# A decoder block with expert retrieval: the next group's front beside this group's selection, in buffers of its own

## The chip, the cores and the metric

The kernel runs on one core of a Trainium2 chip. The metric is the device time of one execution in microseconds (us), lower is better. The engines are named PE (TensorE, matmul), VectorE (DVE in rows), ScalarE (ACT), POOL (GpSimd) and SP (SyncE, which here only issues DMAs).

## The reference

One layer on x of 1024 tokens by 1024 channels, float32:

```python
proj = hn @ w_in                                  # 5888 columns; hn = rms_norm(x)
att  = sliding_window_attention(q_a, k_a, v_a, att_sinks)     # window 128
ret  = silu(g_r) * head_norm(chunkwise_retention(q_r, k_r, v_r))
h    = x + (sigmoid(gate_a) * (att @ w_att) + sigmoid(gate_r) * (ret @ w_ret)) @ w_out
# PEER: 8 heads, two sets of 128 keys, 16 of 128*128 experts for each head and token
v1, i1 = top_k(q1 @ sub_keys_1.T, 16); v2, i2 = top_k(q2 @ sub_keys_2.T, 16)
top, pick = top_k(v1[:, None] + v2[None, :], 16)              # of the 256 sums
gate = softmax(top); index = i1 * 128 + i2                    # of those picked
coef = gate * gelu(hf @ expert_u[index])                      # hf = rms_norm(h)
out  = rms_norm(h + sum(coef * expert_v[index]))
```

## The kernel before

The tokens are 8 tiles of 128, and two tiles are a group (4 groups). Each group goes through a **front**: mixers, projections, and the selection of experts. A list of stages written out by hand sets the front's order. `EARLY` (line 40) holds 67 stages: norm, the projections A0, A1, QR, KR, V, G, WA, GA, GR, WR, WO, attention ("heads", "score", "turn", "mix") and retention ("rheads", "rscore", "rmix", "retT"), the second norm with "hT", and the selection for the first head or two ("query", "keys", "top", "pick", "index"). `LATE` (line 55) holds 35: the other queries and keys first, then top, pick and index of heads 1 to 7, and two "turnidx" (the indices turned to one slot a partition). query is a projection and keys a small matmul on PE; top and pick find the sixteen largest on VectorE, and index works out the experts' numbers there.

After a group's front come its experts. A **u unit** (256 in all, 32 a tile) gathers four times 128 rows of `peer_u` (0.5 MB each, line 559, from POOL) and VectorE forms four dot products with `hn_now` (line 1371). A **v unit** gathers four times 128 rows of `peer_v` and PE adds them, weighted by `zcoef`, into `vsum` (line 795). Both kinds use one ring of 10 row buffers, and a gather is issued when the row ten gathers back has been used. Tiles 3, 4 and 5 have no v units: their coefficients are scattered over all experts ("split", "scat", line 1414 to 1416 and 766, stored in `c_dram`), and from u unit 211 on PE multiplies them with the whole of `peer_v` ("dense", line 777). `load_dense` (line 495) starts once the last turnidx is done.

`program()` (line 94) sets one order for all engines. It walks through the u units with v units in between and hangs front stages on u units; `spread_units(stages, first, end)` spreads them evenly over the units from first to end. Each engine then executes its part of this list in order, with semaphores between them, so a wait on an engine holds everything behind it in the list. The index of a tile's head n must be there before POOL issues the u units 4n to 4n+3 of the tile.

The front's matmul results go through 4 PSUM banks in the order of the list. Weights come in 21 chunks of 2 MB a group (A1: 1 MB) through two buffers: SP issues a chunk once PE has used the chunk two before (line 486), and the first two of a group once PE has done the last queries of the group before (line 489). `x` is loaded to `xh`, the norm writes `hn`, and WO adds its result onto `xh`, which becomes h.

`scores` and `cands` of the selection lie in the same memory as `v_r` and `g_r` (V's and G's results) of the mixers:

```python
scores = vg[:, :, :, :].rearrange(...)            # line 362
act.wait_ge(dve_made, dve_count(g - 1, ("index", None, PH - 1), "index"))   # line 861, ahead of V of the next group
```

"place" (line 1377) copies the turned coefficients of 8 v units onto a diagonal in `zcoef`, room for 16 units, and clears those before.

Of the kernel before, what the change touches and what calls it, by code (L numbers as in the profile page):

```python
# [9 lines left out]
ACT = mybir.ActivationFunctionType  # L10
# [65 lines left out]
QN = 4  # L76
NU = SLOTS // QN
LAG = 3
FIRST_1 = 23
EARLY_FROM = 9  # L80
LATE_AHEAD = 20
LATE_INTO = 12


# [9 lines left out]
def program():  # L94
# [31 lines left out]
    spread([("front", 0, s) for s in LATE[12:]], 0, 22)  # L126
    for g in range(1, GROUPS):
        u0 = 2 * g * NU
        spread_units([("front", g, s) for s in EARLY], u0 - 2 * NU + (FIRST_1 if g == 1 else EARLY_FROM), u0 - LATE_AHEAD)
        spread_units([("front", g, s) for s in LATE], u0 - LATE_AHEAD, u0 + LATE_INTO)  # L130
    for t in DENSE:
        u0 = (t + 1) * NU
# [13 lines left out]
    for p, (kind, tile, i) in enumerate(units):  # L146
        out.append((kind, tile, i))
        if kind == "u":
            if i == 16 and tile + 1 < TILES:
                out.append(("fetch", tile + 1, 0))  # L150
            if i == NU - 1:
                if tile + 1 < TILES:
                    out.append(("load", tile + 1, 0))
                out.append(("gelu", tile, 0))
            elif i == 0 and tile:
                out.append(("coef", tile - 1, 0))
        else:
            if i % 8 == 0 and i < 24:
                out.append(("place", tile, i // 8 + 1))
            n = ROWED.index(tile)  # L160
            if i == NU - 1:
                out.append(("sum", tile, 0))
            elif i == 1 and n:
                out.append(("scale", ROWED[n - 1], 0))
            elif i == 3 and n:
                out.append(("store", ROWED[n - 1], 0))
            elif i == 20:
                out.append(("hfetch", tile, 0))
        if p == before[7]:
# [92 lines left out]
def build_block(nc, x, norm_mix, w_in, att_sinks, w_att, w_ret, w_out, norm_ffn, w_query, keys1, keys2,  # L262
                peer_u, peer_v, norm_final, const_table, rot_table, mask_table, out, h_dram, hn_dram, c_dram):
    with ExitStack() as ctx:
# [3 lines left out]
        def sem(name):  # L268
# [12 lines left out]
        keyT = sb("keyT", [P, 2, P])  # L281
        eps_t = sb("eps_t", [P, 1])
        rows = sb("rows", [P, RING, D])
        zcoef = sb("zcoef", [P, 4, 16, 32])
        dump = sb("dump", [P, CW], mybir.dt.bfloat16)
        small = sb("small", [P, 128])
        top_v = sb("top_v", [P, GT, 2, TOPK])
# [19 lines left out]
        keys_f = sb("keys_f", [P, 2, P])  # L307


        SIZES = dict(wbuf=WBUFS * KD * CW, rot=GT * T_ALL, xh=GT * D, actT=KD * GT * P, qa=GT * 512, ka=GT * P,  # L310
                     va=(GT + 1) * P, kTa=(GT + 1) * P, probs=HEADS * 2 * P, probsT=HEADS * 2 * P, spare=512,
                     attT=4 * GT * P, qk_m=GT * D, vg=2 * GT * D, state=4 * RV, retT_hn=2 * D, pqT=2 * GT * P)
# [7 lines left out]
        xh = in_arena("xh").rearrange("p (t d) -> p t d", t=GT)  # L320
# [33 lines left out]
        zdiag = zcoef[:, :, :, :].rearrange("p j i c -> p j (i c)")  # L354
        v_r, g_r = vg[:, 0], vg[:, 1]

        def retT(g):
            return retT_hn.rearrange("p (k t) -> p k t", k=KD)

        def hn(tile):  # L360
            return retT_hn.rearrange("p (t d) -> p t d", t=GT)[:, tile % GT]
        scores = vg[:, :, :, :].rearrange("p a b d -> p (a b d)").rearrange("p (t s k) -> p t s k", t=GT, s=2 * PH)
        cands = vg[:, :, :, :].rearrange("p a b d -> p (a b d)").rearrange("p (t h c) -> p t h c", t=GT, h=PH)

        def col(n, w=1):
            return small[:, n:n + w]
# [10 lines left out]
        set_up = sem("set_up")  # L377
        keys_turned = sem("keys_turned")
        keys_kept = sem("keys_kept")
        x_landed = [sem(f"x_landed{t}") for t in range(GT)]  # L380
        w_landed = [sem(f"w_landed{b}") for b in range(WBUFS)]
        filled = sem("filled")
# [85 lines left out]
        def _(sp):  # L468
            def loads(g):
                for t in range(GT):  # L470

                    tile = g * GT + t
                    if not is_first(g):
                        sp.wait_ge(stored[t], 32 * g)
                        sp.wait_ge(dve_made, dve_count(g - 1, ("KR", t, 0), "k"))
                    r0 = tile * P
                    sp.dma_start(xh[:, t], x[bass.ds(r0, P), :]).then_inc(x_landed[t], 16)
                    sp.dma_start(rot[:, t], rot_table[bass.ds(r0, P), :]).then_inc(x_landed[t], 16)
                    if is_first(g) and t == 0:
                        sp.dma_start(const[:], const_table).then_inc(consts_landed, 16)  # L480
                for n, (name, which, c0, cw) in enumerate(CHUNKS):
                    buffer, landed = chunk(name)

                    if n >= WBUFS:
                        last = LAST_USE[CHUNKS[n - WBUFS][0]]
                        sp.wait_ge(filled, fill_count(g, last, BANKS_OF[last[0]] - 1))
                    elif not is_first(g):
                        last = LAST_USE[CHUNKS[max(range(n, len(CHUNKS), WBUFS))][0]]
                        sp.wait_ge(filled, fill_count(g - 1, last, BANKS_OF[last[0]] - 1))
                    src = W_DRAM[which].rearrange("(k p) n -> p k n", p=P)[:, :, c0:c0 + cw]  # L490
                    dst = buffer.rearrange("p k n -> p (k n)")[:, 0:src.shape[1] * cw].rearrange(
                        "p (k n) -> p k n", n=cw)
                    sp.dma_start(dst, src).then_inc(landed, 16)
# [71 lines left out]
        def _(pe):  # L565
# [215 lines left out]
            def add_rows(tile, i):  # L781
                if i == 0:
                    if rowed(tile):
                        pe.wait_ge(vsum_read, rowed(tile))
                    else:
                        pe.wait_ge(keys_kept, 1)
                if i % 8 == 0:
                    pe.wait_ge(coef_placed, 4 * rowed(tile) + i // 8 + 1)
                for j in range(QN):
                    n = GATHER[("v", tile, i, j)]  # L790
                    pe.wait_ge(row_landed[n % RING], landed_in(n))
                for half in range(2):
                    for j in range(QN):
                        n = GATHER[("v", tile, i, j)]
                        last = pe.matmul(vsum[half][32 * j:32 * j + 32, :], zcoef[:, j, i % 16],  # L795
                                         rows[:, n % RING, half * CW:(half + 1) * CW],
                                         start=(i == 0), stop=(i == NU - 1))
                last.then_inc(used_pe, 1)
# [27 lines left out]
        def _(act):  # L826
# [14 lines left out]
            def front(g, stage):  # L841
                kind, t, n = stage
                toks = slice(t * P, t * P + P) if t is not None else None
                if kind == "norm":
# [12 lines left out]
                    act.activation(hn(tile), xh[:, t], ACT.Copy, scale=col(RSTD + t)).then_inc(act_made, 1)  # L857
                elif kind == "V":

                    if not is_first(g):  # L860
                        act.wait_ge(dve_made, dve_count(g - 1, ("index", None, PH - 1), "index"))
                    drain_to(g, stage, 0, v_r[:, t, n * CW:(n + 1) * CW])
                    act.sem_inc(act_made, 1)
                elif kind == "G":
                    drain_to(g, stage, 0, g_r[:, t, n * CW:(n + 1) * CW], ACT.Silu)
                    act.sem_inc(act_made, 1)
                elif kind == "heads":
# [72 lines left out]
                elif kind == "query":  # L940
# [12 lines left out]
            for kind, a, b in PROGRAM:  # L953
# [6 lines left out]
                elif kind == "coef":  # L960
# [5 lines left out]
                    else:  # L966
                        n = rowed(a)
                        if n >= 2:
                            act.wait_ge(coef_placed, 4 * (n - 1))
# [61 lines left out]
        def _(dve):  # L1031
# [41 lines left out]
            def front(g, stage):  # L1073
# [287 lines left out]
            for kind, a, b in PROGRAM:  # L1361
# [15 lines left out]
                elif kind == "place":  # L1377
                    if b == 0:
                        dve.wait_ge(coef_turned, a + 1)
                    n = rowed(a)  # L1380
                    if 4 * n + b >= 2:
                        dve.wait_ge(used_pe, 8 * (4 * n + b - 1))
                    at, new, old = 33 * 8 * (b % 2), 16 * (b // 2), 16 * (1 - b // 2)
                    coefs = coefT[:, n % 2].rearrange("p (j i) -> p j i", j=4)
                    dve.memset(zdiag[:, :, at + old:at + old + 33 * 7 + 1:33], 0.0)
                    dve.tensor_copy(zdiag[:, :, at + new:at + new + 33 * 7 + 1:33],
                                    coefs[:, :, 8 * b:8 * b + 8]).then_inc(coef_placed, 1)
# [81 lines left out]
```

## Time and profile before

| | us |
|---|---|
| median of 3 runs | 4033.61 (4028.83 to 4035.81) |
| the profiled execution | 4031.45 |
| its span | 4029.7 |
| PE busy | 2699.1 (67%) |
| VectorE busy | 2184.2 (54%) |
| POOL busy | 1603.7 (40%) |
| ScalarE busy | 394.4 (10%) |
| DMA | 1191.04 MB, mean 296 GB/s |

Busy time is the sum of an engine's instructions; the span is from the first to the last instruction of the profiled execution. An engine's share of the whole span is a mean over stretches of very different kinds, so the rows below go by stretch.

### The profile page before, as it was taken

To read this page: it belongs to the slowest core of one execution; us is meant where nothing else is said; L and a number is where in the kernel's file an instruction comes from. 1 tells how busy PE (TensorE), PEld (TensorE's weight loads), DVE (VectorE), ACT (ScalarE), POOL (GpSimd) and SP (SyncE) were. 2 spreads that over 40 slices of the span, in tenths; PEclk is the share of its full clock that TensorE was granted. 3 is DMA by queue.
4 is the path that set the end of the run, shared out by engine and by line. 5 is a ranking of instruction groups with operands and counts; after the bars stand their busy time and mean duration, and the time that the engine had idled before them with its cause. 6 is when DMAs were issued, how large, how long until landed. Compare 5 with 4: busy or idle time off the path is not lost.

```text
span 4029.7 us, 29493 instructions
## 1 busy us (share of the span) xinstructions
PE 2699.1 (67%) x9530; PEld 1528.8 (38%) x9530; DVE 2184.2 (54%) x5227; ACT 394.4 (10%) x841; POOL 1603.7 (40%) x1680
## 2 busy tenths in 40 slices
PE   8997008897512788753257888653234989999996
PEld 4545004444301344431034443441122656555553
DVE  2215984535697554558966545679864544333101
ACT  1211001201000121100011221110000000000000
POOL 0002332224554454456433434454344544444444
PEclk9999558998755899876568889785556999999998
DMA  4236665579986899899668788897589999999987
GB/s 149 102 135 248 233 215 208 209 252 344 390 312 235 303 369 358 335 371 378 239 234 318 292 296 301 348 369 288 212 311 341 354 354 376 369 363 366 349 301 295
DMA packets 389289, 1191.04 MB, mean 296 GB/s; under 512 B 30416, under 2 KB 84688, under 8 KB 384016
## 3 DMA queue, kind: packets, MB, share of 16 engines
q0 software_dynamic: 240080, 873.84, 58.5%
q1 hardware_dynamic: 140848, 272.84, 18.6%
q10 hardware_dynamic: 8208, 42.47, 2.6%
q8 instruction: 77, 1.26, 0.1%
q14 instruction: 76, 0.62, 0.0%
HBM read 1151.29 MB, written 37.75 MB: 295 GB/s over the span
## 4 chain that ended last, share of the span: by engine, by line
PE 48%; DVE 28%; DMA 14%; issue 5%; POOL 3%; ACT 2%; DVEq 0%; SPq 0%; ACTq 0%; POOLq 0%
PE work L573 22%; PE work L777 12%; DVE rows L1371 11%; DMA rows<-in_peer_v,indexT 8%; DMA rows<-in_peer_u,index_of 6%; PE vsum L795 6%; POOL rows L559 3%; PE work L738 2%; PE work L766 2%; DVE one_a L1414 2%; PE work L567 2%; DVE arena L1048 1%; DVE one_b L1416 1%; DVE arena L1329 1%; DVE arena L1321 1%
## 5 line engine op out<-in xcount | busy, mean ns | idle before, releaser
L559 POOL DMA_INDIRECT rows<-in_peer_u,index_of x1024 | 988.5, 965 | 1973.6 <-DVE dots L1371 706.5
L1371 DVE CUSTOM_DVE_ANT_0 rows<-rows,hn_now 128x1024 f32<-128x1024 f32 x1024 | 1201.7, 1219 | 272.7 <-DMA rows<-in_peer_u,index_of 243.7
L573 PE MATMUL work<-arena 128*128 128x512 f32 (+1 forms) x2176 | 976.2, 606 | 71.0 <-issue 40.7
L559 POOL DMA_INDIRECT rows<-in_peer_v,indexT x640 | 608.1, 950 | 434.2 <-PE vsum L795 205.2
L777 PE MATMUL work<-arena 128*128 128x512 f32 x1536 | 689.4, 606 | 29.3 <-DMA arena<-c_dram 29.3
L795 PE MATMUL vsum<-rows,zcoef 128*32 128x512 f32 x2560 | 408.7, 769 | 370.4 <-DMA rows<-in_peer_v,indexT 370.4
L573 PEld LDWEIGHTS work<-arena 128*128 128x128 f32 x2176 | 425.5, 200 | 584.5 <-issue 573.5
L777 PEld LDWEIGHTS work<-arena 128*128 128x128 f32 x1536 | 477.3, 315 | 254.6 <-issue 62.7
L766 PE MATMUL work<-one_b,one_a 128*128 128x128 f32 x768 | 171.6, 393 | 447.7 <-DVE one_b L1416 447.7
L1426 DVE TENSOR_TENSOR arena<-work,arena 128x512 f32<-128x512 f32 x96 | 66.4, 692 | 587.6 <-PE work L777 587.6
L766 PEld LDWEIGHTS work<-one_b,one_a 128*128 128x128 f32 x768 | 148.3, 287 | 495.7 <-DVE one_b L1416 493.3
L795 PEld LDWEIGHTS vsum<-rows,zcoef 128*32 128x32 f32 x2560 | 83.6, 129 | 600.8 <-issue 597.0
L837 ACT ACTIVATE arena<-work 128x512 f32<-128x512 f32 (+1 forms) x256 | 150.3, 587 | 1216.0 <-PE work L573 490.6
L738 PE MATMUL work<-arena 128*128 128x256 f32 x1024 | 240.8, 396 | 9.7 <-issue 6.5
L738 PEld LDWEIGHTS work<-arena 128*128 128x128 f32 x1024 | 202.0, 200 | 54.7 <-issue 22.1
L567 PE MATMUL work<-const,arena 128*128 128x128 f32 x488 | 83.0, 328 | 135.7 <-ACT arena L857 83.6
L1414 DVE TENSOR_SCALAR one_a<-const,keys_f,dots 128x128 f32<-128x128 f32 x384 | 108.7, 355 | 69.3 <-PE work L766 62.0
L567 PEld LDWEIGHTS work<-const,arena 128*128 128x128 f32 x488 | 71.3, 171 | 167.8 <-ACT arena L857 78.5
L567 PE MATMUL work<-const,index_f 128*128 128x128 f32 x8 | 2.2, 368 | 188.4 <-DVEq L1348 188.4
L837 ACT ACTIVATE stage_c<-work 128x512 f32<-128x512 f32 x96 | 57.3, 597 | 540.7 <-PE work L766 480.7
L1260 DVE TENSOR_TENSOR arena<-work,arena 128x512 f32<-128x512 f32 x16 | 11.1, 692 | 164.4 <-PE work L573 164.4
L1371 DVE DVE_READ_ACCUMULATOR2_ANT dots<- 128x1 f32 x1024 | 85.4, 83 | 0.0
(155 smaller groups left out, 1399.6 us busy)
## 6 DMA issues: line engine op xcount, KB each, us to landing
arena<-in_w_in SPq DMA_DIRECT2D x44, 2048.0 KB, 10.8
arena<-in_peer_v SPq DMA_DIRECT2D x16, 4096.0 KB, 16.0
arena<-in_peer_w_query SPq DMA_DIRECT2D x16, 2048.0 KB, 20.1
c_dram<-stage_c ACTq DMA_DIRECT2D x24, 1024.0 KB, 6.8
arena<-c_dram SPq DMA_DIRECT2D x48, 512.0 KB, 31.3
arena<-in_w_ret_branch SPq DMA_DIRECT2D x8, 2048.0 KB, 10.4
arena<-in_w_out SPq DMA_DIRECT2D x8, 2048.0 KB, 11.6
rows<-in_peer_u,index_of POOLq DMA_INDIRECT x1024, 6.6
```

The source lines that it names most:

```text
L559: pool.indirect_dma_start(rows[:, n % RING], None, table, bass.IndirectOffsetOnAxis(ap=places, axis=0),).then_inc(row_landed[n % RING], 16)
L567: return pe.transpose(dst, src, ident)
L573: last = pe.matmul(bank[:, 0:cw], lhs[:, k], weights[:, k, c0:c0 + cw], start=(k == 0), stop=(k == steps - 1))
L738: last = pe.matmul(bank[:, half * 256:(half + 1) * 256], w[:, k, c0:c0 + P], actT[:, k], start=(k == 0), stop=(k == KD - 1))
L766: last = pe.matmul(bank[:, j * P:(j + 1) * P], one_a[:, j], one_b[:, j], start=True, stop=True)
L777: last = pe.matmul(bank[:, :], by_key[:, :, b], slab[:, bg % 2, b, half * CW:(half + 1) * CW], start=(b == 0), stop=(b == BG - 1))
L795: last = pe.matmul(vsum[half][32 * j:32 * j + 32, :], zcoef[:, j, i % 16], rows[:, n % RING, half * CW:(half + 1) * CW], start=(i == 0), s ...
L837: act.activation(dst, src, func).then_inc(act_step, 1)
L1048: ins = dve.match_replace(values, top[:, 0:8], values, LOWEST)
L1371: dve.tensor_tensor_reduce(out=rows[:, n % RING], in0=rows[:, n % RING], in1=hn_now[:], scale=1.0, scalar=0.0, op0=ALU.mult, op1=ALU.add, ...
L1414: dve.tensor_scalar(one_a[:, j], iota, keys_f[:, 0, token:token + 1], dots[:, a % 2, token:token + 1], ALU.is_equal, ALU.mult)
L1426: dve.tensor_tensor(part_acc, bank[:, :], part_acc, ALU.add).then_inc(dve_step, 1)
```

## The change

It does five things.

1. `scores` and `cands` get a buffer of their own in the arena (4096 floats a partition), and V's wait at line 861 for the last index of the group before goes. In its place "keys" of head 0 waits for that index.
2. `xh` as a buffer goes (2048 floats); it now is `g_r`. `x` is loaded into `hn`, where the norm works in place, with `v_r` taking its squares. For the residual x is read again from memory into `g_r`, after retT has used G's result, ahead of the chunk WO0 on SP; "WO" waits for it (`x_again`).
3. `zcoef` shrinks from 16 units to 8 (1024 floats less); place goes by 4 units and there are 8 a tile instead of 4.
4. EARLY of group g goes from u0 - 84 to u0 - 36 (u0 is the group's first u unit; group 1 from unit 2); before, from u0 - 55 to u0 - 20 (group 1 from unit 23 to 44).
5. LATE of group g goes from u0 - 36 to u0 + 12; before, from u0 - 20 to u0 + 12.

```diff
-FIRST_1 = 23
-EARLY_FROM = 9
-LATE_AHEAD = 20
+EARLY_AHEAD = 84
+LATE_AHEAD = 36
 LATE_INTO = 12
...
-        spread_units([("front", g, s) for s in EARLY], u0 - 2 * NU + (FIRST_1 if g == 1 else EARLY_FROM), u0 - LATE_AHEAD)
+        spread_units([("front", g, s) for s in EARLY], max(2, u0 - EARLY_AHEAD), u0 - LATE_AHEAD)
...
-            if i % 8 == 0 and i < 24:
-                out.append(("place", tile, i // 8 + 1))
+            if i % 4 == 0 and i < 28:
+                out.append(("place", tile, i // 4 + 1))
...
-        zcoef = sb("zcoef", [P, 4, 16, 32])
+        zcoef = sb("zcoef", [P, 4, 8, 32])
...
+        xh = g_r
...
-        scores = vg[:, :, :, :].rearrange("p a b d -> p (a b d)").rearrange("p (t s k) -> p t s k", t=GT, s=2 * PH)
+        scores = in_arena("scores").rearrange("p (t s k) -> p t s k", t=GT, s=2 * PH)
...
+                        sp.wait_ge(filled, fill_count(g - 1, ("hT", t, 0), 1))
                         sp.wait_ge(dve_made, dve_count(g - 1, ("KR", t, 0), "k"))
...
-                    sp.dma_start(xh[:, t], x[bass.ds(r0, P), :]).then_inc(x_landed[t], 16)
+                    sp.dma_start(hn(tile), x[bass.ds(r0, P), :]).then_inc(x_landed[t], 16)
...
+                    if name == "WO0":
+                        for t in range(GT):
+                            sp.wait_ge(filled, fill_count(g, ("retT", t, 0), 1))
+                            sp.dma_start(xh[:, t], x[bass.ds((g * GT + t) * P, P), :]).then_inc(x_again[t], 16)
...
-                        act.wait_ge(stored[t], 32 * g)
-                        act.wait_ge(hn_loaded, 1)
-                    act.activation(hn(tile), xh[:, t], ACT.Square, accum_out=col(SS + t)).then_inc(act_step, 1)
+                        act.wait_ge(filled, fill_count(g - 1, ("rmix", GT - 1, 0), 3))
+                    act.activation(v_r[:, t], hn(tile), ACT.Square, accum_out=col(SS + t)).then_inc(act_step, 1)
...
-                    if not is_first(g):
-                        act.wait_ge(dve_made, dve_count(g - 1, ("index", None, PH - 1), "index"))
                     drain_to(g, stage, 0, v_r[:, t, n * CW:(n + 1) * CW])
...
+                    if g:
+                        act.wait_ge(stored[t], 32 * g)
                     drain_to(g, stage, 0, g_r[:, t, n * CW:(n + 1) * CW], ACT.Silu)
...
+                    if n == 0 and g:
+                        act.wait_ge(dve_made, dve_count(g - 1, ("index", None, PH - 1), "index"))
                     drain_to(g, stage, 0, scores[:, :, 2 * n:2 * n + 2, :],
...
+                    if n == 0:
+                        dve.wait_ge(x_again[t], 16 * (g + 1))
...
-                    if 4 * n + b >= 2:
-                        dve.wait_ge(used_pe, 8 * (4 * n + b - 1))
+                    if 8 * n + b >= 2:
+                        dve.wait_ge(used_pe, 4 * (8 * n + b - 1))
```

How the order moves, at two places. On VectorE, in the selection of group 0 that is left for the u units (L1295 to L1302 is "pick", L1371 a u unit's sums), before:

```order
L1295 TENSOR_TENSOR arena<-top_v 128x256 x2
L1044 MAX pick_v<-arena 128x8 x2
L1046 MAX_INDEX pick_i<-pick_v,arena 128x8 x2
L1048 MATCH_REPLACE arena<-pick_v,arena 128x256 x2
L1050 MAX pick_v<-arena 128x8 x2
L1052 MAX_INDEX pick_i<-pick_v,arena 128x8 x2
L1302 TENSOR_TENSOR expg<-pick_v 128x32
L1371 ISA rows,dots<-rows,hn_now 128x1024
L1371 ISA dots 128x1
```

and in the changed kernel (the same pick is L1305 to L1312; L1131 to L1141 is A1 of group 1):

```order
L1305 TENSOR_TENSOR arena<-top_v 128x256 x2
L1052 MAX pick_v<-arena 128x8 x2
L1054 MAX_INDEX pick_i<-pick_v,arena 128x8 x2
L1056 MATCH_REPLACE arena<-pick_v,arena 128x256 x2
L1058 MAX pick_v<-arena 128x8 x2
L1060 MAX_INDEX pick_i<-pick_v,arena 128x8 x2
L1312 TENSOR_TENSOR expg<-pick_v 128x32
L1131 TENSOR_TENSOR arena<-work,arena 128x2x8
L1132 TENSOR_TENSOR arena<-work,arena 128x2x8
L1133 COPY arena<-work 128x2x48
L1138 COPY arena<-work 128x128
```

A result of PE for group 1 is now taken up between two steps of group 0's selection; before, only u units stood there.

On PE, from the last query of group 0 (16 matmuls of 128x256) to the first projections of group 1, before:

```order
L738 MATMUL work<-arena 128x256 x16
L750 MATMUL work<-keyT,arena 128x128 x4
L567 MATMUL work<-const,index_f 128x128 x2
L567 MATMUL work<-const,arena 128x128 x16
L573 MATMUL work<-arena 128x512 x16
```

and in the changed kernel:

```order
L746 MATMUL work<-arena 128x256 x16
L758 MATMUL work<-keyT,arena 128x128 x4
L575 MATMUL work<-const,arena 128x128 x16
L581 MATMUL work<-arena 128x512 x16
L581 MATMUL work<-arena 128x256 x16
```

The two turns of the index (`index_f`, "turnidx", which follow the last index of group 0) no longer stand ahead of group 1's norm and A0 on PE.

## Rows read from the trace of the kernel before

**Rows 1.** The page: busy time; then 40 slices, in tenths busy and GB/s.
```profile
PE 2699.1 (67%) x9530; PEld 1528.8 (38%) x9530; DVE 2184.2 (54%) x5227; ACT 394.4 (10%) x841; POOL 1603.7 (40%) x1680
...
PE   8997008897512788753257888653234989999996
...
DVE  2215984535697554558966545679864544333101
...
DMA  4236665579986899899668788897589999999987
GB/s 149 102 135 248 233 215 208 209 252 344 390 312 235 303 369 358 335 371 378 239 234 318 292 296 301 348 369 288 212 311 341 354 354 376 369 363 366 349 301 295
```

**Rows 2.** Busy time in ten stretches.
```profile
core 0: us, PE busy (x) PEld busy (x) DVE busy (x) ACT busy (x) POOL busy (x), PEclk, DMA share, GB/s
...
353.00:575.00 222.00, 31.77 (x157) 26.81 (x155) 197.99 (x600) 9.00 (x19) 84.68 (x87) 0.58 0.69 241
575.00:957.00 382.00, 310.55 (x938) 155.86 (x939) 171.69 (x321) 59.33 (x139) 104.72 (x108) 0.89 0.65 237
957.00:1277.00 320.00, 116.62 (x550) 61.74 (x548) 258.44 (x737) 16.62 (x29) 176.39 (x185) 0.64 0.92 345
1277.00:1690.00 413.00, 332.36 (x1109) 159.77 (x1110) 215.65 (x396) 66.90 (x152) 176.17 (x184) 0.89 0.85 317
1690.00:2053.00 363.00, 130.00 (x625) 75.43 (x624) 283.76 (x795) 24.09 (x41) 191.61 (x200) 0.66 0.88 331
2053.00:2538.00 485.00, 386.18 (x1363) 200.32 (x1362) 268.55 (x557) 81.41 (x177) 181.12 (x188) 0.88 0.80 292
2538.00:2981.00 443.00, 195.70 (x946) 136.21 (x944) 358.98 (x1014) 43.13 (x74) 202.02 (x207) 0.65 0.77 291
2981.00:3102.00 121.00, 42.13 (x184) 28.05 (x184) 65.95 (x143) 8.96 (x15) 56.82 (x58) 0.56 0.95 363
3102.00:4030.00 928.00, 835.79 (x2658) 510.89 (x2658) 281.53 (x476) 18.25 (x44) 416.00 (x442) 0.95 0.94 347
```

**Rows 3.** The same stretches, instructions of L1371 alone (8 a u unit).
```profile
353.00:575.00 222.00, 94.52 (x164) 0.58 0.69 241
575.00:957.00 382.00, 107.36 (x184) 0.89 0.65 237
957.00:1277.00 320.00, 142.42 (x240) 0.64 0.92 345
1277.00:1690.00 413.00, 145.63 (x248) 0.89 0.85 317
```

**Rows 4.** Waits from 575 to 957: us in total, times, longest.
```profile
PE work L567 <- DVEq L1348: 188.4, 1, 188.4
```

**Rows 5.** Busy time in three short stretches (columns of rows 2).
```profile
1014.00:1088.00 74.00, 41.42 (x194) 25.11 (x193) 44.27 (x99) 4.78 (x8) 43.93 (x48) 0.76 1.01 387
1263.00:1391.00 128.00, 75.78 (x237) 38.58 (x238) 77.43 (x185) 15.28 (x34) 45.06 (x48) 0.74 0.70 256
1391.00:1481.00 90.00, 83.88 (x312) 39.35 (x310) 47.00 (x77) 17.73 (x46) 46.87 (x48) 0.96 0.97 372
```

**Rows 6.** Timeline at QR of group 2: start, us, what, idle before it.
```profile
1333.87 9.44 PE L573 MATMUL work<-arena 128*128 128x512 f32 x16 [11.59 <-issue]
...
1343.36 0.42 DVE L1150 TENSOR_TENSOR arena<-work,arena 128x256 f32<-128x256 f32 x1 [17.75 <-PE work L573]
```

**Rows 7.** Groups of lines; L493's landing times; its issue for group 1 (timeline).
```profile
L1386 DVE COPY zcoef<-coefT 128x32 f32<-128x32 f32 x20 | 3.4, 172 | 5.5 <-PE vsum L795 2.8 <-issue 1.2 <-DVE arena L1426 0.9
L1385 DVE MEMSET zcoef<- 128x32 f32 x20 | 1.7, 85 | 0.0
...
L951 ACT ACT_TABLE_LOAD x7 | 9.0, 1283 | 1.3 <-ACT arena L837 0.5 <-ACT stage_c L837 0.5
...
DMA to landing us min/median/max: 7.6/12.7/32.3
...
386.38 1.00 SPq L493 DMA_DIRECT2D arena<-in_w_in  x2
```

More of the change, by code:

```diff
@@ L307, in build_block @@
         keys_f = sb("keys_f", [P, 2, P])
-        SIZES = dict(wbuf=WBUFS * KD * CW, rot=GT * T_ALL, xh=GT * D, actT=KD * GT * P, qa=GT * 512, ka=GT * P,
+        SIZES = dict(wbuf=WBUFS * KD * CW, rot=GT * T_ALL, actT=KD * GT * P, qa=GT * 512, ka=GT * P,
                      va=(GT + 1) * P, kTa=(GT + 1) * P, probs=HEADS * 2 * P, probsT=HEADS * 2 * P, spare=512,
-                     attT=4 * GT * P, qk_m=GT * D, vg=2 * GT * D, state=4 * RV, retT_hn=2 * D, pqT=2 * GT * P)
+                     attT=4 * GT * P, qk_m=GT * D, vg=2 * GT * D, state=4 * RV, retT_hn=2 * D, pqT=2 * GT * P,
+                     scores=GT * 2 * PH * NKEY)
         arena = sb("arena", [P, sum(SIZES.values())])
@@ L319, in build_block @@
         rot = in_arena("rot").rearrange("p (t n) -> p t n", t=GT)
-        xh = in_arena("xh").rearrange("p (t d) -> p t d", t=GT)
         actT = in_arena("actT").rearrange("p (k t) -> p k t", k=KD)
@@ L361, in hn @@
             return retT_hn.rearrange("p (t d) -> p t d", t=GT)[:, tile % GT]
-        scores = vg[:, :, :, :].rearrange("p a b d -> p (a b d)").rearrange("p (t s k) -> p t s k", t=GT, s=2 * PH)
-        cands = vg[:, :, :, :].rearrange("p a b d -> p (a b d)").rearrange("p (t h c) -> p t h c", t=GT, h=PH)
+        scores = in_arena("scores").rearrange("p (t s k) -> p t s k", t=GT, s=2 * PH)
+        cands = in_arena("scores").rearrange("p (t h c) -> p t h c", t=GT, h=PH)
         def col(n, w=1):
@@ L379, in build_block @@
         keys_kept = sem("keys_kept")
+        x_again = [sem(f"x_again{t}") for t in range(GT)]
         x_landed = [sem(f"x_landed{t}") for t in range(GT)]
@@ L786, in add_rows @@
                         pe.wait_ge(keys_kept, 1)
-                if i % 8 == 0:
-                    pe.wait_ge(coef_placed, 4 * rowed(tile) + i // 8 + 1)
+                if i % 4 == 0:
+                    pe.wait_ge(coef_placed, 8 * rowed(tile) + i // 4 + 1)
                 for j in range(QN):
@@ L794, in add_rows @@
                         n = GATHER[("v", tile, i, j)]
-                        last = pe.matmul(vsum[half][32 * j:32 * j + 32, :], zcoef[:, j, i % 16],
+                        last = pe.matmul(vsum[half][32 * j:32 * j + 32, :], zcoef[:, j, i % 8],
                                          rows[:, n % RING, half * CW:(half + 1) * CW],
@@ L856, in front @@
                     act.wait_ge(dve_made, dve_count(g, stage, "rstd"))
-                    act.activation(hn(tile), xh[:, t], ACT.Copy, scale=col(RSTD + t)).then_inc(act_made, 1)
+                    act.activation(hn(tile), hn(tile), ACT.Copy, scale=col(RSTD + t)).then_inc(act_made, 1)
                 elif kind == "V":
-                    if not is_first(g):
-                        act.wait_ge(dve_made, dve_count(g - 1, ("index", None, PH - 1), "index"))
                     drain_to(g, stage, 0, v_r[:, t, n * CW:(n + 1) * CW])
@@ L968, in _ @@
                         if n >= 2:
-                            act.wait_ge(coef_placed, 4 * (n - 1))
+                            act.wait_ge(coef_placed, 8 * (n - 1))
                         act.activation(coefT[:, n % 2], bank[:, 0:P], ACT.Copy).then_inc(coef_turned, 1)
@@ L1380, in _ @@
                     n = rowed(a)
-                    if 4 * n + b >= 2:
-                        dve.wait_ge(used_pe, 8 * (4 * n + b - 1))
-                    at, new, old = 33 * 8 * (b % 2), 16 * (b // 2), 16 * (1 - b // 2)
+                    if 8 * n + b >= 2:
+                        dve.wait_ge(used_pe, 4 * (8 * n + b - 1))
+                    at, new = 33 * 4 * (b % 2), 8 * (b // 2)
+                    old = (new - 8) % 32
                     coefs = coefT[:, n % 2].rearrange("p (j i) -> p j i", j=4)
-                    dve.memset(zdiag[:, :, at + old:at + old + 33 * 7 + 1:33], 0.0)
-                    dve.tensor_copy(zdiag[:, :, at + new:at + new + 33 * 7 + 1:33],
-                                    coefs[:, :, 8 * b:8 * b + 8]).then_inc(coef_placed, 1)
+                    dve.memset(zdiag[:, :, at + old:at + old + 33 * 3 + 1:33], 0.0)
+                    dve.tensor_copy(zdiag[:, :, at + new:at + new + 33 * 3 + 1:33],
+                                    coefs[:, :, 4 * b:4 * b + 4]).then_inc(coef_placed, 1)
                 elif kind == "sum":
```

## The prediction

> **What bounds the kernel now.** I read the page first: the slices of the span, then its waits, then busy time by stretch, then two short stretches and one stall. The slices [rows 1] show no single bound. PE is at 9 in the last eight slices and swings between 0 and 8 before; VectorE swings the other way, and the DMA share swings too. So I cut the span where the work changes. EARLY is the front up to the first "index" of a group, mostly projections. LATE is the other seven heads' selection, mostly VectorE. A u unit is 8 records of L1371 (a sum and its read-out, four times), so the counts of [rows 3] give the units of a stretch.
>
> In [rows 2] the rows are in order: front of group 0; LATE 0; EARLY 1; LATE 1; EARLY 2; LATE 2; EARLY 3; LATE 3; the last scatters; the dense tail. In the EARLY stretches PE is busy 310.6 of 382, 332.4 of 413 and 386.2 of 485 us (0.81, 0.80, 0.80), VectorE about half. In LATE it is the reverse: VectorE 0.89, 0.81, 0.78, 0.81, PE 0.14 to 0.44. A unit costs 222/20.5 = 10.8 us in LATE 0 and 320/30 = 10.7 in LATE 1, but 382/23 = 16.6, 413/31 = 13.3 and 485/31 = 15.6 in EARLY (the last by the list, u 138 to 169). PE even stood 188.4 us in one wait of group 1 for the last index of group 0 [rows 4]. EARLY and LATE take turns, and each leaves the other's engine half idle. The tail from 3102 on is PE (835.8 of 928 us).
>
> The third bound is bytes. From 353 to 3102 the rates times the lengths of [rows 2] give 820 MB; the fastest long stretch moved 345 GB/s, the tail's fullest slices 364 to 376 [rows 1]. At 369 these bytes take 2222 of the 2749 us, so no overlap can give more than 527 us.
>
> The Trainium skill (Perfetto Trace Analysis, Optimization Strategy) says that where the most-contended engine changes over time, interleaving those regimes may help; these rows are such regimes.
>
> **The change, part by part.** It moves EARLY g+1 to 84 units before the group's first and LATE to 36 before: group 1 EARLY at u 2 to 28 (now 23 to 44), group 2 at 44 to 92 (73 to 108), group 3 at 108 to 156 (137 to 172); LATE at 28 to 76, 92 to 140, 156 to 204 (44 to 76, 108 to 140, 172 to 204). So EARLY 1 lies beside LATE 0, and the first 32 units of EARLY 2 and 3 beside LATE 1 and 2. Nothing from u 204 moves, and the tail needs the last turnidx, so I leave 3102 to the end as it is.
>
> (i) u 0 to 43.5, now 353 to 957: 604 us. PE work 31.8 + 310.6 = 342 us and VectorE work 198.0 + 171.7 less the 15.5 units that come after (15.5 x 4 x 1.15 us, 71) = 299 now stand in u 0 to 28. How well do two engines overlap? Time over the sum of PE and VectorE busy is 382/482 = 0.79 in EARLY 1, 128/153 = 0.84 where LATE 1 meets EARLY 2, and 90/131 = 0.69 in the best piece with real work on both [rows 5]. Bounds: 342/0.81 = 422 us (PE at its best share) and 641 x 0.84 = 538. I take the best piece, 641 x 0.69 = 442: it holds projections beside u units with PE the fuller of the two, as u 0 to 28 will (342 against 299). The 15.5 units after that hold little front; [rows 5] has 8.1 units in 74 us, so 141 us. Sum 583: a gain of **21** (bounds +41 and -75).
>
> (ii) 957 to 1690, 61 units, 733 us. Bytes: 345 x 0.320 + 317 x 0.413 = 241 MB, and 1 MB for x again. PE 449 and VectorE 474 us of work, spread over twice the length. Then bytes come first. At the 345 GB/s that LATE 1 moved with VectorE at 0.81: 702 us, a gain of **31** (at 369: 656, +77).
>
> (iii) 1690 to 2538, 64 units, 848 us, 263 MB. With the scatters' matmuls and VectorE work in it I take LATE 2's 331 GB/s: 794, a gain of **54** (at 369: 713, +135).
>
> (iv) 2538 to 3102, 44 units, 564 us. Only queries and keys move ahead; VectorE keeps its 359 us of 443 at 0.81. The thinner spread of the same work is worth up to 425/0.81 = 525, 39 us, and as little as 0. I take **15**, since the scatters' VectorE work stays.
>
> What it costs:
> - 20 more place steps (x20 to x40): 0.085 + 0.172 us each [rows 7], 5 us. Their wait on PE asks for the v unit before, as now.
> - x again: 8 loads of 0.5 MB ahead of WO0 on SP's queue. They wait for retT, which PE has passed before GR1, and WO0 waits for GR1 anyway. So the queue stands no longer. WO on VectorE waits for them several projections later: 0 beyond the bytes above, bounds 0 and 25 us (half a landing of 12.7 for each of four groups).
> - First weights of group 1: SP issued them at 386.38 [rows 7], when query 7 was done. That was 190 us early; now A0 is at u 3, some 35 us after 353. Landing takes 12.7 us (7.6 to 32.3): 10 us, bounds 0 and 32. VectorE, and behind it the gathers, waits there too. In groups 2 and 3 three units of some 11 us lie between query 7 and A0, just past the 32.3.
> - ScalarE's tables: "pick" asks for Exp amid Silu, Sigmoid and Sqrt. A load is 1.283 us; 7 of 32 picks had one [rows 7]. 21 picks now lie in EARLY, up to two loads each, 54 us of an engine that is 10% busy [rows 1], behind which "index" waits: 10 us, bounds 0 and 54.
> - The new waits for rmix, the stored h and the last index look back a stage or more: 0. If the index were late, keys, and behind it all of ScalarE, would stand.
>
> The other way, the stall at 1333.87 goes: weights that PE (11.6) and VectorE (17.8) awaited [rows 6], as QR follows A0 at 13 stages in 7 units; after, 11 in 8. What is late next is VectorE's "top" and "pick" between PE's stages. It is counted in (ii).
>
> Sum: 21 + 31 + 54 + 15 - 25 = 96 us. The profiled execution took 4031.45 us (span 4029.7), the median of the runs shown is 4033.61, so nothing is to be added: **3935 us**.
>
> **A rule that speaks against it.** In EARLY the granted clock was 0.89, in LATE 0.64 to 0.66 with PE at 0.36 [rows 2], that is a mix of 2.4 and 1.2 GHz. Thinner PE work may be granted less. The Trainium skill (TensorE: Matmul & The Clock Gate, What's actually happening) says the default state is throttled and activity releases the throttle; these rows agree. It is rival D.
>
> **The rivals.**
> - A, slower: the waits add up. Each engine takes its queue in order; a projection late on PE holds VectorE's sums, these hold the ring of ten rows, and the ring holds the v rows that PE needs. For it: where LATE 1 and EARLY 2 meet, 128 us held 75.8 of PE and 77.4 of VectorE [rows 5]. Against it: the QR weights caused part of that, and the piece at 1391 ran at 0.69. With 0.84 throughout: (i) 538 + 141 = 679, -75; (ii) 923 x 0.84 = 775, -42; (iii) 1068 x 0.84 = 897, -49; (iv) +15, costs -25: 4207 us. For (i) alone it decides from (604 - 141)/641 = 0.72.
> - B, nearly nothing: (ii) and (iii) keep their mean rates of 329 and 309 GB/s, because gathers wait for the ring and not for bytes. For it: [rows 5] moved 256 GB/s where both engines worked. Gain 21 + 15 - 25 = 11: 4020.
> - C, more: bytes at 369 GB/s and PE at 0.81 in (i): 41 + 77 + 135 + 39 - 25 = 267, 3764. For it: 387 GB/s in the light piece.
> - D: EARLY 1 at 0.64 for 0.89: PE 310.6 x 0.89/0.64 + 31.8 = 464, /0.81 = 573, + 141 = 714, -110; (ii) and (iii) stay byte-bound. 4031 + 110 - 31 - 54 - 15 + 25 = 4066. Against it: PE's share in u 0 to 28 is no lower than in EARLY now.
>
> **How the numbers follow.** Forecast 0.61 (3850 to 4000), A 0.10, B 0.15 (half within 0.2% of now), C 0.10, D 0.04. 0.2%, about 8 us, is what a measurement of this kernel can tell from no change. Slower is A and D, 0.14; same half of B, 0.08; faster the rest, 0.78. The range takes in the forecast and B whole and the nearer part of C: 3850 to 4035, leaving out A, D and some 0.06 of C.
>
> **What would show it.** Right: u 28 at about 353 + 442; the first dense matmul near 3006 instead of 3102; no wait of 188 us for the index; granted clock in the middle between 0.75 and 0.85; DMA share above 0.9 from 1000 to 2500; the tail 928 us long. Wrong: VectorE's idle time before PE's results growing by over 100 us, or A0 of group 1 waiting for weights by over 30, or a tail of another length.

## The result and the profile after

The changed kernel (its line numbers are some ten higher: L1371 is now L1381, L573 is L581) takes 3817.59 us (median of 4 runs, 3816.27 to 3825.29), the one before 4031.22 on the same chip. The ratio is 0.9473, with a 95% interval of 0.9457 to 0.949: 213 us less. The forecast was 3935 within 3850 to 4035, so the direction was right, but the gain was put at less than half of what it is, and the time lies outside the range. Two kernels below had one execution far from their others (5974.75 us in e10, 14810.25 in e9), and their times leave it out.

The page's slices of the changed kernel (PE, VectorE, DMA share, GB/s), to be laid beside [rows 1]:

```profile
PE   7998788855676865567578756332447899998996
...
DVE  2215777575888556579775676888763443333101
...
DMA  4345765899898999998879989877799999999987
GB/s 154 110 143 211 255 229 190 301 352 360 313 353 309 366 406 370 386 351 330 308 258 365 370 335 377 330 282 295 267 352 342 353 376 377 367 360 347 353 309 293
```

PE's zeros are gone and VectorE no longer swings against it. The swing that is left is after slice 25, where only LATE 3 and scatters remain. Busy time in stretches that end at about the same u units as those of [rows 2] (unit 44, 105, 168, 213, end), columns as there. The first two lines together are stretch (i); they part at 789, where VectorE began the sums of unit 28 (its first L1381 after EARLY 1's last step started at 789.05):

```profile
353.00:789.00 436.00, 358.19 (x1132) 202.30 (x1132) 312.18 (x852) 75.77 (x168) 113.17 (x117) 0.89 0.70 253
789.00:901.00 112.00, 56.05 (x257) 38.98 (x257) 76.54 (x135) 8.59 (x14) 71.70 (x77) 0.74 0.98 372
...
901.00:1581.00 680.00, 454.64 (x1622) 224.56 (x1622) 474.82 (x1137) 84.76 (x181) 350.50 (x366) 0.80 0.94 355
1581.00:2354.00 773.00, 511.16 (x1959) 272.78 (x1960) 548.18 (x1352) 105.95 (x218) 378.07 (x391) 0.80 0.90 339
2354.00:2896.00 542.00, 203.33 (x911) 127.96 (x911) 413.59 (x1112) 45.30 (x77) 262.59 (x268) 0.59 0.84 314
2896.00:3823.00 927.00, 833.26 (x2657) 510.10 (x2655) 283.00 (x492) 18.26 (x44) 416.26 (x442) 0.96 0.94 346
```

The same for the sums' line alone (8 records a u unit), which shows that the stretches hold nearly the units of before:

```profile
353.00:789.00 436.00, 129.10 (x222) 0.89 0.70 253
789.00:901.00 112.00, 76.20 (x128) 0.74 0.98 372
...
901.00:1581.00 680.00, 289.03 (x487) 0.80 0.94 355
1581.00:2354.00 773.00, 300.53 (x509) 0.80 0.90 339
2354.00:2896.00 542.00, 209.84 (x358) 0.59 0.84 314
```

Beside the forecast, in us:

| stretch | before | forecast | measured |
|---|---|---|---|
| (i) u 0 to 28 | | 442 | 436 |
| (i) the rest, to u 44 | | 141 | 112 |
| (i) whole | 604 | 583 | 548 |
| (ii) | 733 | 702 | 680 |
| (iii) | 848 | 794 | 773 |
| (iv) | 564 | 549 | 542 |
| tail | 928 | 928 | 927 |
| costs apart | | 25 | 0 |

The misses are 6 + 29 + 22 + 21 + 7 + 1 + 25 = 111 us, and 3935 - 111 = 3824 is the profiled execution (3825.29) to within 1.3 us.

Busy time on VectorE did not change (474 and 474 us in (ii)), its idle time did. The seven largest waits of VectorE for the front's and the scatters' matmuls in the changed kernel (us in total, times, longest):

```profile
DVE arena L1268 <- PE work L581: 111.0, 16, 19.2
DVE arena L1280 <- PE work L581: 61.4, 14, 8.2
DVE one_a L1425 <- PE work L774: 47.4, 22, 5.5
DVE arena L1173 <- PE work L631: 37.0, 4, 29.0
DVE arena L1114 <- PE work L581: 34.2, 7, 10.6
DVE arena L1158 <- PE work L581: 27.4, 6, 7.2
DVE arena L1219 <- PE work L676: 26.0, 7, 8.1
```

and in e1_memory_only, below, which has the same code in the order of before:

```profile
DVE arena L1268 <- PE work L581: 166.8, 15, 22.6
DVE arena L1158 <- PE work L581: 90.4, 16, 17.2
DVE arena L1280 <- PE work L581: 73.9, 14, 12.7
DVE arena L1173 <- PE work L631: 72.3, 10, 28.9
DVE one_a L1425 <- PE work L774: 59.2, 24, 9.7
DVE arena L1114 <- PE work L581: 44.8, 7, 10.9
DVE arena L1219 <- PE work L676: 41.4, 7, 7.7
```

549 us against 344 is 204 us less. VectorE's busy time is the same in both (2186.9 and 2187.8 us), so its idle time had to fall by what the span lost, 209 us; what the lists add is where it fell. The other waits nearly cancel: for gathers (L1381) it waited 41 us more (247.8, now 288.5), for ScalarE at L1263 and L1228 48 us less (156.2, now 108.4). L1268 is WR and L1158 QR and KR: projections VectorE stood and waited for. Now it does the other group's selection or more u units in that time.

### The profile page after: what moved, and what is told of

Read it like the earlier page. It is cut to its first block, busy times and chain, and to the rows that moved or that the text cites. A ratio compares the mean times of both kernels' runs of the same rounds, so it can differ in the third digit from the quotient of the medians.

```text
span 3823.5 us, 29560 instructions
## 1 busy us (share of the span) xinstructions
PE 2734.9 (72%) x9530; PEld 1549.3 (41%) x9530; DVE 2187.8 (57%) x5267; ACT 404.6 (11%) x849; POOL 1604.0 (42%) x1680
## 4 chain that ended last, share of the span: by engine, by line
PE 42%; DVE 28%; DMA 18%; issue 5%; POOL 4%; ACT 2%; DVEq 0%; SPq 0%; ACTq 0%; POOLq 0%
PE work L581 16%; PE work L785 12%; DVE rows L1381 11%; DMA rows<-in_peer_v,indexT 10%; DMA rows<-in_peer_u,index_of 7%; PE vsum L803 6%; POOL rows L567 4%; PE work L746 3%; PE work L774 2%; DVE one_a L1425 2%; DVE arena L1056 1%; PE work L575 1%; DVE one_b L1427 1%; DVE arena L1339 1%; DVE arena L1331 1%
## 5 line engine op out<-in xcount | busy, mean ns | idle before, releaser
L1381 DVE CUSTOM_DVE_ANT_0 rows<-rows,hn_now 128x1024 f32<-128x1024 f32 x1024 | 1203.5, 1217 | 318.6 <-DMA rows<-in_peer_u,index_of 288.5
L581 PE MATMUL work<-arena 128*128 128x512 f32 (+1 forms) x2176 | 972.6, 604 | 51.2 <-DVEq L1178 20.4
L581 PEld LDWEIGHTS work<-arena 128*128 128x128 f32 x2176 | 424.0, 199 | 570.3 <-issue 537.5
L1381 DVE DVE_READ_ACCUMULATOR2_ANT dots<- 128x1 f32 x1024 | 84.1, 82 | 0.0
L1268 DVE TENSOR_TENSOR arena<-work,arena 128x512 f32<-128x512 f32 x16 | 11.1, 692 | 111.0 <-PE work L581 111.0
L1427 DVE TENSOR_TENSOR one_b<-const,keys_f 128x512 f32<-128x512 f32 x96 | 65.5, 682 | 0.0
```

What stands on the lines that cost most here:

```text
L581: last = pe.matmul(bank[:, 0:cw], lhs[:, k], weights[:, k, c0:c0 + cw], start=(k == 0), stop=(k == steps - 1))
L1381: dve.tensor_tensor_reduce(out=rows[:, n % RING], in0=rows[:, n % RING], in1=hn_now[:], scale=1.0, scalar=0.0, op0=ALU.mult, op1=ALU.add, ...
L1427: dve.tensor_tensor(one_b[:], iota.unsqueeze(1).to_broadcast([P, 4, P]), keys_f[:, 1, 4 * b:4 * b + 4].unsqueeze(2).to_broadcast([P, 4, P] ...
```

## The experiments

Each kernel ran beside the one before on the same chip; ratios are to that one, with 95% intervals.

**Do the buffers alone do anything?** e1_memory_only keeps the changed kernel's memory, waits, place steps and second read of x, with the order of before:

```diff
-        spread_units([("front", g, s) for s in EARLY], max(2, u0 - EARLY_AHEAD), u0 - LATE_AHEAD)
-        spread_units([("front", g, s) for s in LATE], u0 - LATE_AHEAD, u0 + LATE_INTO)
+        spread_units([("front", g, s) for s in EARLY], u0 - 2 * NU + (23 if g == 1 else 9), u0 - 20)
+        spread_units([("front", g, s) for s in LATE], u0 - 20, u0 + LATE_INTO)
```

> The changed kernel's buffers, waits, second read of x and 4-unit place steps, with the order of before (EARLY of group 1 at u 23 to 44, of groups 2 and 3 from u0 - 55 to u0 - 20, LATE from u0 - 20). Theory (the time comes from EARLY of the next group standing beside LATE of this one, the buffers only allow it): 4031 plus 5 for the place steps and up to 12 for the 4 MB read again, so 4031 to 4048. Rival (the dropped wait of V for the last index, or a lighter load of x before the norm, gives a good part by itself): under 3960.

4035.71 us, ratio 1.0007 (0.9994 to 1.002). In the order of before, the buffers and the dropped wait give nothing and cost nothing that can be measured. The gain comes with the order, which they make possible.

**Is the second read of x paid for?** e4_x_once:

```diff
-                            sp.wait_ge(filled, fill_count(g, ("retT", t, 0), 1))
-                            sp.dma_start(xh[:, t], x[bass.ds((g * GT + t) * P, P), :]).then_inc(x_again[t], 16)
...
-                    if n == 0:
-                        dve.wait_ge(x_again[t], 16 * (g + 1))
```

> The changed kernel without the second read of x and its wait; WO adds onto what is left in the buffer, so the residual x is left out of h. It measures what the 4.2 MB cost. If bytes bind where they are read: 4.2 MB at 355 GB/s, 12 us less, 3806. If they are hidden: 3818 within 4.

3818.83 us, ratio 0.9471 (0.9455 to 0.9488), against 3817.59 and 0.9473: the second read costs nothing that can be measured. (This kernel leaves the residual x out of h.)

**Is the gain made group by group?** e2_group1_only:

```diff
+        if g == 1:
             spread_units([("front", g, s) for s in EARLY], max(2, u0 - EARLY_AHEAD), u0 - LATE_AHEAD)
             spread_units([("front", g, s) for s in LATE], u0 - LATE_AHEAD, u0 + LATE_INTO)
+        else:
+            spread_units([("front", g, s) for s in EARLY], u0 - 2 * NU + 9, u0 - 20)
+            spread_units([("front", g, s) for s in LATE], u0 - 20, u0 + LATE_INTO)
```

> The changed kernel with only group 1 moved ahead (EARLY 1 at u 2 to 28, LATE 1 at u 28 to 76), groups 2 and 3 placed as before. Theory (each meeting of EARLY and LATE pays for itself): the first 43.5 u units keep their gain of about 58 us, some 10 more from the thinner LATE 1: 3955 to 3975. Rival (the gain is one of the whole pipeline, for instance a rate of bytes that only holds when all groups are moved): under 30 us of gain, over 4000.

3919.98 us, ratio 0.9722 (0.9705 to 0.9739): more than both expected, some 112 us of the 213. Its trace has the first 44 units as in the changed kernel, and then LATE 1 over 48 units with no EARLY 2 beside it yet:

```profile
902.00:1176.00 274.00, 58.72 (x265) 12.14 (x265) 246.45 (x685) 10.28 (x18) 177.01 (x184) 0.56 0.96 364
```

Its sums of L1385 there are 240 records, 30 units, which took 320 us in [rows 2, 3]. So these units gained 46 us with no EARLY beside them, and VectorE's busy share went from 0.81 to 0.90. The top, pick and index stages of LATE 1 now stand over some 31 units instead of 21, and its queries lie ahead of this stretch, with 58 us of PE's and 12 us of VectorE's work; the run does not part the two. I had given the thinner LATE 10 us.

**Side by side, or thinner?** e10_early_crowded moves EARLY onto LATE but keeps both as dense as before (first two lines); e3_ahead_74_20 stretches EARLY as well and leaves LATE (the rest).

```diff
+        spread_units([("front", g, s) for s in EARLY], max(2, u0 - 73), u0 - (40 if g == 1 else 38))
+        spread_units([("front", g, s) for s in LATE], u0 - 20, u0 + LATE_INTO)
...
-EARLY_AHEAD = 84
+EARLY_AHEAD = 74
-LATE_AHEAD = 36
+LATE_AHEAD = 20
```

> LATE where it stood before (u0 - 20 to u0 + 12) and EARLY as short as before (35 units, group 1 in 22), only moved onto LATE: EARLY 1 at u 2 to 24, EARLY 2 at 55 to 90, EARLY 3 at 119 to 154. Against e1_memory_only it changes the place of EARLY and nothing of its pace. Theory (standing side by side is what pays): 3880 to 3920. Rival (what pays is that the work of a unit gets thinner, EARLY over 48 units and LATE over 48; side by side without that, each waits for the other, as in the two shifted runs that lost): 3980 to 4050.

> EARLY from u0 - 74 to u0 - 20, LATE from u0 - 20 as before: EARLY g+1 still stands beside all of LATE g's VectorE work, but that lies in 21 units, not 31. Theory (the pooled work of PE and VectorE in a unit sets its time, so crowding VectorE's part costs): 3840 to 3900. Rival (the pace of EARLY alone counts, as thinner projections never wait for their weights; 54 units are thinner than 48): 3820 or less.

e10: 3953.61 us, ratio 0.9815 (0.9795 to 0.9835), between the two theories. e3: 3869.8 us, ratio 0.9601 (0.9585 to 0.9618), as the theory had it. In a chain from e1: side by side at the same pace 82 us (4035.7 to 3953.6), EARLY thinner 84 (to 3869.8), LATE thinner and EARLY shorter again 52 (to 3817.6). The three steps aren't clean of each other, since EARLY's length also sets how much of it LATE meets. In this chain side by side alone is a little over a third. The seven waits above are 408 us in e10's trace; these three carry 266 of them:

```profile
DVE arena L1268 <- PE work L581: 147.3, 15, 22.9
DVE arena L1280 <- PE work L581: 70.9, 12, 12.5
...
DVE arena L1158 <- PE work L581: 47.6, 12, 7.0
```

**Weights that land late, and bytes.** e5 and e6 leave out the loads of all projection weights of groups 1 to 3 in the kernel before and in the changed one (PE then multiplies with group 0's last chunks, so their results are wrong and other experts are picked; POOL's busy time for the gathers stays, 1603 us against 1604):

```diff
                 for n, (name, which, c0, cw) in enumerate(CHUNKS):
                     buffer, landed = chunk(name)
+                    if g:
+                        continue
```

> The kernel before with the projections' weights of groups 1 to 3 not loaded (129 MB less; PE multiplies with the last chunks of group 0, and no wait for a chunk is left). With the same done to the changed kernel it tells what weights have to do with the gain of 213 us. Theory (the gain is VectorE's work filling the time that PE's projections take, and the reverse): this falls by what weight waits (41 us at L573) and bytes cost, to 3850 to 3960, and the changed kernel stays 150 or more below it. Rival (weights that land late make EARLY slow, and the change only gives them time): this falls to 3850 or less and the changed one hardly, a distance under 80.

> The changed kernel with the same weights left out. Theory (bytes are now what (ii) and (iii) run into, at 355 and 339 GB/s): 86 MB less in them frees up to 240 us, of which VectorE's and PE's own work lets half through: 3640 to 3740. Rival (the waits between engines set it, not bytes): 3780 to 3818.

e5: 3916.23 us, ratio 0.9723 (0.9697 to 0.975). e6: 3752.1 us, 0.9318 (0.9296 to 0.9339). The distance stays 164 us, so some 49 of the 213 have to do with weights, their waits and bytes together; the rival falls. Waits are part of it: the projections' matmuls (L573) of the kernel before stood 40.7 us that its trace puts down to "issue"; in e5 that is 0.8 us, so these were waits for weights, and in the changed kernel it is 6.6. e6 missed both of its expectations, and its windows for (ii) and (iii) say why:

```profile
886.00:1529.00 643.00, 446.48 (x1622) 222.19 (x1622) 473.93 (x1137) 84.19 (x180) 350.39 (x365) 0.81 0.82 308
1529.00:2285.00 756.00, 501.63 (x1953) 270.36 (x1952) 546.26 (x1350) 106.41 (x218) 376.55 (x391) 0.82 0.78 289
```

With 43 MB less in each, (ii) went from 680 to 643 us and (iii) from 773 to 756, where 43 MB at 355 GB/s would be 121. The rates sank to 308 and 289 instead. But (ii) is two halves, 30 units where LATE 1 meets EARLY 2 and 31 of EARLY 2 alone; first the changed kernel, then e6:

```profile
901.00:1268.00 367.00, 246.97 (x867) 117.80 (x867) 292.00 (x786) 57.59 (x135) 178.20 (x185) 0.79 0.89 331
1268.00:1581.00 313.00, 207.68 (x755) 106.76 (x755) 182.81 (x352) 27.16 (x46) 172.30 (x182) 0.80 1.00 383
...
886.00:1245.00 359.00, 246.29 (x867) 118.81 (x867) 292.08 (x787) 57.46 (x135) 176.48 (x183) 0.80 0.75 272
1245.00:1529.00 284.00, 200.19 (x755) 103.38 (x755) 181.85 (x351) 26.73 (x45) 173.91 (x183) 0.83 0.92 352
```

The first half lost 24 of 121 MB and 8 us. The second, which had run at a share of 1.00 and 383 GB/s, lost 20 of 120 MB and 29 us, where 20 MB at 383 GB/s are 52. So bytes, or waits for weights, weighed in the half that the mean hides, and hardly in the other. The mean share of 0.94 did not mean that bytes set the time of (ii). The Trainium skill (Perfetto Trace Analysis, Identifying the Most-Contended Engine) says that with 16 DMA engines occupancy misleads; the first half, with a share of 0.89, agrees.

**Further ahead still?** e7_four_earlier and e8_eight_earlier start the tail sooner:

```diff
-EARLY_AHEAD = 84
-LATE_AHEAD = 36
-LATE_INTO = 12
+EARLY_AHEAD = 88
+LATE_AHEAD = 40
+LATE_INTO = 8
-DENSE_FROM = 211
+DENSE_FROM = 205
...
-u0 + (18 if t == DENSE[-1] else NU))
+u0 + (12 if t == DENSE[-1] else NU))
```

e8 goes on to LATE from u0 - 44 (group 1: - 40) to u0 + 4, scatters by unit 201 and dense from 202.

> The changed kernel with EARLY from u0 - 88, LATE from u0 - 40 to u0 + 8, the last tile's scatters done by unit 204 and the dense part from unit 205. Theory (the tail is PE's, 833 of 927 us, and PE is at 0.38 in the 542 us ahead of it, so the tail may begin 6 units sooner): 3740 to 3780. Rival (the tail's bytes, DMA share 0.94, set it, and its slab only moves into stretches that need theirs): 3795 or more.

> The same carried on: EARLY from u0 - 88, LATE from u0 - 44 (group 1: - 40) to u0 + 4, scatters by 201, dense from 202. Theory: 3700 to 3760. Rival: as before it, 3795 or more; or the crowded scatters of VectorE (32 in 7 units, 70 us) and the early index take back what PE gains, above the run before.

The theory missed both times: 3855.07 us, ratio 0.9572 (0.955 to 0.9594), and 3946.05, 0.979 (0.9767 to 0.9812), both slower than the changed kernel. The rivals' bounds hold, though e7's did not foresee a loss. e7's windows, which end at about the same units as (i), (ii) and (iii), then at the first dense matmul and at the end:

```profile
353.00:945.00 592.00, 442.53 (x1496) 258.34 (x1497) 403.45 (x1053) 95.25 (x194) 188.11 (x198) 0.86 0.73 270
945.00:1593.00 648.00, 428.39 (x1557) 211.36 (x1555) 460.55 (x1072) 77.37 (x171) 345.32 (x362) 0.81 0.95 360
1593.00:2363.00 770.00, 514.06 (x1999) 280.90 (x1998) 547.99 (x1352) 108.20 (x221) 378.70 (x390) 0.80 0.89 340
2363.00:2872.00 509.00, 181.49 (x782) 113.16 (x783) 385.80 (x1062) 42.31 (x72) 228.78 (x233) 0.57 0.80 298
2872.00:3851.00 979.00, 848.11 (x2704) 512.24 (x2702) 311.39 (x542) 18.25 (x44) 449.87 (x478) 0.94 0.94 347
```

(i) took 44 us more than in the changed kernel (592 against 548), with EARLY 1 in 22 units instead of 26 and four more units of LATE 1 in it; (ii) gave 32 of them back (648 against 680). What was lost for good came later. The 38.7 units from 2363 to 2872 took 13.1 us each, where those of (iv) took 12.1, with the last tile's scatters in 10 units instead of 16. So the tail began 24 us sooner in place of 75, and it grew from 927 to 979 by the six units that now lie in it.

e8 in its first and fourth window, cut in the same way:

```profile
353.00:962.00 609.00, 442.99 (x1488) 258.28 (x1487) 413.68 (x1089) 97.79 (x196) 188.32 (x198) 0.85 0.71 262
...
2447.00:2918.00 471.00, 171.34 (x763) 109.57 (x763) 356.02 (x977) 40.81 (x70) 206.78 (x211) 0.58 0.77 288
```

It lost 61 us in (i), 22 in (ii) and 10 in (iii). Its scatters stand in 7 units, and the 34.5 units from 2447 took 13.7 us each. The tail began 26 us later than in the changed kernel (2920.3 against 2894.0), though nine units sooner in the list, and was 1029 us long.

**The other way: thinner.** e9_late_thinner spreads the VectorE part of LATE 1 and 2 further (below, with 36 for the 33); e11_thinner_both is that with EARLY 1 longer, by the 33; e12_late0_thinner adds the last line, LATE 0:

```diff
+        turn = u0 - (33 if g == 1 else LATE_AHEAD)
+        spread_units([("front", g, s) for s in EARLY], max(2, u0 - EARLY_AHEAD), turn)
+        spread_units([("front", g, s) for s in LATE[:12]], turn, u0 - 21)
+        spread_units([("front", g, s) for s in LATE[12:]], u0 - 21, u0 + (LATE_INTO if g == GROUPS - 1 else 22))
...
-    spread([("front", 0, s) for s in LATE[12:]], 0, 22)
+    spread([("front", 0, s) for s in LATE[12:]], 0, 26)
```

> The changed kernel with top, pick and index of heads 1 to 7 of groups 1 and 2 spread from u0 - 21 to u0 + 22 instead of to u0 + 12. Theory (VectorE's work per unit still limits the stretches where both stand, 95 us for 8 units against 74 in light ones): 3770 to 3810. Rival (what VectorE saves there it pays later in EARLY's second half, or the indices come late for POOL): 3815 or more.

> The run before with EARLY 1 over u 2 to 31 instead of 2 to 28 (the units after it are light, 105 us for 15.5 at 388 GB/s). Theory: 5 to 15 us below the run before. Rival: the light units are full of bytes already, and EARLY there costs what it saves: within 5 of it.

> The run before (e11) with LATE 0's top, pick and index over u 0 to 26 instead of 0 to 22. Theory (the first 28 units, 13 to 16 us each, hold the fullest mix of PE and VectorE, so thinner pays): 5 to 15 us less than e11. Rival (index n comes at unit 3.7 n, and POOL asks for it some two units before 4 n, so the gathers stand for it): 5 us or more above e11.

e9: 3787.75 us, ratio 0.9392 (0.9376 to 0.9408). e11: 3782.11, 0.9387 (0.9371 to 0.9402). e12: 3780.35, 0.9384 (0.9364 to 0.9405). e9 is 30 us under the changed kernel, as expected. e11 and e12 can't be told from e9 or from each other, so e12 missed what its theory (5 to 15 us less) and its rival (5 us more) said. e11's windows for (ii) and (iii):

```profile
896.00:1558.00 662.00, 447.90 (x1610) 220.35 (x1611) 474.23 (x1137) 83.28 (x177) 345.39 (x362) 0.81 0.95 360
1558.00:2311.00 753.00, 509.82 (x1989) 275.51 (x1987) 545.72 (x1350) 109.20 (x221) 377.20 (x391) 0.83 0.91 347
```

Against 680 and 773 they gain 18 and 20 us, with the same busy times. e11 is 35 us under the changed kernel.

## Why the prediction was wrong

**The bound, right.** EARLY and LATE took turns and left each other's engine idle; the seven waits of VectorE on PE fell by 204 us while its work stayed. The tail was as forecast, 927 us for 928. The first dense matmul moved ahead by 208 us (3102.5 to 2894.0), not 96.

**(i), u 0 to 28: right in the time, in part by luck.** I forecast 641 us of work times 0.69, 442 us; it took 436. But the work was 358 + 312 = 670 us and the ratio 436/670 = 0.65, so two errors of some 5% cancelled. Why PE and VectorE were busy for 29 us more was not found. The granted clock was 0.89, so rival D did not come.

**(i), the light units: mis-sized by 29 us, the largest term.** I priced them at 74 us for 8.1 units, from a piece where POOL issued 48 gathers, six a unit. Up to unit 35 there are no v units, so these units hold 77 gathers and took 112 us. At the row's 74/48 = 1.54 us a gather that is 119: the gather is the better measure. Most of them also run at the rate of that row, 387 GB/s at a share of 1.01:

```profile
795.00:901.00 106.00, 56.05 (x257) 38.98 (x257) 70.59 (x125) 8.27 (x13) 68.54 (x74) 0.74 1.01 387
```

So bytes would have priced them as well. In e6, with 3 MB of 42 less, the same units took 106 us at 366 GB/s; whether 387 is a ceiling there no run shows.

**(ii) and (iii): the step that failed in kind.** I took them as set by bytes, at the rates that LATE 1 and 2 had shown (345 and 331 GB/s), and said that the stall by weights would be counted there. The changed kernel moved 355 and 339; e11 got 360 and 347 from the same bytes and e2 364 in LATE 1 alone, by order only, and e6 saved 37 and 17 us without 43 MB in each, mostly in the half of (ii) that ran at 383 GB/s. The mean rate of a stretch was a result of how well the engines overlap and no ceiling. The sign that I named, a DMA share above 0.9 from 1000 to 2500, came as 0.94, 0.90 and 0.84 in (ii) to (iv). The term missed 22 and 21 us. That EARLY and LATE each gain by being thinner, 84 and 52 us in the chain of experiments, was nowhere in my sum but for the 15 us in (iv), where 22 came.

**The costs: none showed, 25 us too many.** Place: 40 steps, busy 9.9 us for the 5.1 of [rows 7], and 2.9 us of waiting for PE; 4.8 us of VectorE's time that it had. First weights of group 1: PE went from the norm straight into A0, in the timeline

```profile
400.05 1.97 PE L575 MATMUL work<-const,arena 128*128 128x128 f32 x8 [2.43 <-ACT arena L864]
401.81 1.91 PE L581 MATMUL work<-arena 128*128 128x512 f32 x2
```

Tables: 18 of the 32 picks had a load instead of 7 (of loads of all kinds there are 56 instead of 48),

```profile
L959 ACT ACT_TABLE_LOAD x18 | 23.1, 1283 | 2.6 <-ACT arena L845 1.8 <-ACT stage_c L845 0.5
```

but VectorE waited for an Exp once, 8.9 us, as before (8.6). Each cost was worked out as if nothing lay beside it, and here other work did. Taking 10 us from a bound of 0 to 32, because a bound had been found, was the fault.

**The rivals.** A (waits add up, 0.84 of the sum) is refuted for this order, where time over the sum was 0.65 in u 0 to 28 and 0.73 in (ii) and (iii). But packing costs: e8, with EARLY and the last scatters in fewer units, gave back 128 us, 61 of them in (i). Its seven waits of VectorE are 381 us for 344, so they carry some 37 of the 128. B (nothing) fell. C, 3764, was nearer than the forecast in size and wrong in its reason, as bytes at 369 GB/s do not set the time of these stretches. All the terms erred to the same side, because for each but u 0 to 28 I chose the row that was nearer to the kernel as it was; the range inherited that.

**What stays open**: how far the 49 us that go with the weights are waits (34 us of PE's went) and how far bytes, why packing costs what it does, and what holds a mixed unit at about 11 us (680/61), since neither PE (0.67 busy in (ii)) nor VectorE (0.70) nor, in the half at a share of 0.89, bytes do. Waits in the one order for all engines are what seems left; no run measured that by itself.

## What to carry to other kernels

Where engines that work in one order alternate between two kinds of work, laying them side by side pays, but in the chain of runs here some three fifths came from thinning: the same stages over more units, so that a result is more often there when its reader comes. Crowd them again and part of the gain goes. Do not read the DMA rate or share of a long stretch as a ceiling unless it stays put when bytes are taken away or the order changes, and look at its parts first. Price light units by the gathers they hold, not by the unit.

## What was not expected of the hardware

A DMA share of 1.01 in 106 us at 387 GB/s stood beside one of 0.94 at 355, and taking 43 MB of 242 away at 0.94 freed 37 of 680 us, 29 of them in the half that ran at 1.00: over the whole the share fell to 0.82 and the rate to 308 GB/s. With 11 more loads of Exp's table for "pick", 1.283 us each, VectorE's wait for an Exp stayed at 8.9 us.
